# The sample heads' loads move from GpSimd's queue to ScalarE's in a two-layer decoder kernel

**Profile.** One profiled execution on the slowest core, in us unless ns is written; L12 is line 12 of the kernel. 1 busy time (PEld: TensorE's weight loads), 2 busy tenths in 40 slices (PEclk: granted clock), 3 DMA queues, 4 the chain that ended last, 5 costly groups with the idle time before them and its releaser, 6 DMA issues.

```text
span 2182.8 us, 38536 instructions
## 1 busy us (share of the span) xinstructions
PE 2073.6 (95%) x15443; PEld 1945.9 (89%) x15443; DVE 1335.9 (61%) x1964; ACT 847.2 (39%) x1175; POOL 209.2 (10%) x344
## 2 busy tenths in 40 slices
PE   7999999999999999999999999995999999999994
PEld 7998889999999999999988899994888888888873
DVE  5554457665555542345543666655788787888876
ACT  4311222543433222234122225433455555555644
POOL 0002231010000000000022310102000000000011
PEclk9999999999999999999999999997999999999996
DMA  4232238557222232222422384633677777787775
GB/s 177 81 116 84 91 103 283 171 180 282 93 89 96 87 97 93 92 88 79 119 86 79 128 278 151 189 99 120 214 241 243 239 249 247 225 262 238 241 263 165
DMA packets 108637, 352.37 MB, mean 161 GB/s; under 512 B 14168, under 2 KB 18328, under 8 KB 108248
## 3 DMA queue, kind: packets, MB, share of 16 engines
q1 hardware_dynamic: 87464, 278.46, 39.6%
q0 software_dynamic: 21056, 72.21, 10.0%
HBM read 304.80 MB, written 46.27 MB: 161 GB/s over the span
## 4 chain that ended last, share of the span: by engine, by line
PE 66%; DVE 14%; issue 7%; DMA 6%; ACT 6%; POOL 1%; ACTq 0%; SPq 0%; DVEq 0%; POOLq 0%
PE ps L1847 52%; PE ps L1841 7%; DVE w_lo L1135 6%; ACT w_hi L761 4%; DMA raw<-slabs 4%; PE ps L2151 3%; DVE gsum L1726 1%; PE ps L2153 1%; DVE usum L1737 1%; PE ps L2165 1%; DVE ma_parts L1767 1%; PE ps L2171 1%; DVE den L1365 1%; DVE yt L1762 0%; DMA mlstm_reciprocals<-den 0%
## 5 line engine op out<-in xcount | busy, mean ns | idle before, releaser
L1135 DVE TENSOR_TENSOR w_lo<-raw,w_hi 128x1024 fp32r<-128x1024 f32 x487 | 601.2, 1235 | 306.0 <-ACT w_hi L761 303.7
L761 ACT ACTIVATE w_hi<-raw 128x1024 fp32r<-128x1024 f32 x488 | 508.9, 1051 | 440.9 <-PE ps L1847 393.4
L1847 PE MATMUL ps<-h_hi,w_hi 128*128 128x260 f32 x2544 | 526.8, 288 | 21.7 <-DVE h_lo L1144 13.6
L1847 PE MATMUL ps<-h_hi,w_lo 128*128 128x260 f32 x2544 | 514.6, 284 | 0.0
L1847 PE MATMUL ps<-h_lo,w_hi 128*128 128x260 f32 x2544 | 513.9, 284 | 0.0
L1847 PEld LDWEIGHTS ps<-h_hi,w_hi 128*128 128x128 f32 x2544 | 396.9, 190 | 36.7 <-DVE w_lo L1135 22.0
L1847 PEld LDWEIGHTS ps<-h_hi,w_lo 128*128 128x128 f32 x2544 | 394.4, 189 | 0.0
L1847 PEld LDWEIGHTS ps<-h_lo,w_hi 128*128 128x128 f32 x2544 | 394.2, 190 | 0.0
L2151 PE MATMUL ps<-hg,w_hi 128*128 128x320 f32 x1408 | 375.3, 349 | 16.2 <-DVE w_lo L1135 12.9
L2153 PE MATMUL ps<-hg,w_lo 128*128 128x160 f32 x1408 | 334.8, 238 | 0.0
L2151 PEld LDWEIGHTS ps<-hg,w_hi 128*128 128x128 f32 x1408 | 266.2, 189 | 36.1 <-DVE w_lo L1135 24.0
(11 more groups left out here) (362 smaller groups left out, 2595.0 us busy)
## 6 DMA issues: line engine op xcount, KB each, us to landing
raw<-slabs SPq DMA_DIRECT2D x489, 512.0 KB, 4.2
gates_kept<-sq SPq DMA_DIRECT2D x64, 260.0 KB, 2.2
gs<-gates_kept POOLq DMA_DIRECT2D x64, 260.0 KB, 3.6
token_slots<-zeros POOLq DMA_DIRECT2D x1, 9600.0 KB, 34.7
rows_in<-token_slots POOLq DMA_DIRECT2D x9, 512.0 KB, 4.4
Cs<-ml_C POOLq DMA_DIRECT2D x8, 512.0 KB, 6.8
kb<-mlstm_key_query_rows POOLq DMA_DIRECT2D x8, 512.0 KB, 6.7
qb<-mlstm_key_query_rows POOLq DMA_DIRECT2D x8, 512.0 KB, 8.2
```

The lines of the kernel that those rows point to most:

```text
L761: nc.scalar.activation(w_hi[:, n % SPL], raw[:, place(n)], ACT.Copy).then_inc(hi_ready, 1)
L1135: tt_op(w_lo[:, n % SPL], raw[:, place(n)], w_hi[:, n % SPL].bitcast(F32), ALU.subtract).then_inc(lo_ready, 1)
L1847: ins = mm(out[:, hf], wgt_part[:, slot, tile], in_part[:, kk, HALF * hf:HALF * (hf + 1)], start=first and not ends and in_part is in_hi, ...
```

**Starting point.**

| | before |
|---|---|
| time, median of 3 | 2181.29 us (2179.46 to 2182.74) |
| profiled execution | 2184.47 us, its span 2182.8 us |
| TensorE matmul busy | 2073.6 us (95%) |
| VectorE busy | 1335.9 us (61%) |
| ScalarE busy | 847.2 us (39%) |
| GpSimd busy | 209.2 us (10%) |
| `Cs` loads, GpSimd | 8 of 512 KB, 6.8 us to landing |
| `kb` loads, GpSimd | 8 of 512 KB, 6.7 us to landing |
| `qb` loads, GpSimd | 8 of 512 KB, 8.2 us to landing |

**Computes.**

```python
# per sample token and head (DEC_BATCH 8, ML_HEADS 4, ML_DH 128)
C_new = w_c * C + w_s * outer(v, k)
n_new = w_c * n + w_s * k
h = (C_new @ q) / max(abs(n_new @ q), exp(-m))
```

**Patch.** ScalarE issues the loads of `Cs`, `kb` and `qb` instead of GpSimd, in the same program order as its fills, and takes over the waits that guard them. For heads 2 and 3 the three loads now come together, after the wait for the store of head h - 2; before, `kb` and `qb` were issued ahead of that wait. GpSimd keeps the stores.

```diff
 (GpSimd)
             pool.wait_ge(ml.sem, ml.after("h", H * l + H - 1))
             pool.wait_ge(st_C, 16 * H * (l + 1))
             pool.wait_ge(st_nm, 48 * (l + 1))
-            pool.wait_ge(kq_rows_stored, 16 * (l + 1))
-            def across(to, a, h, landed):
...
-            for h in range(2):
-                pool.dma_start(Cs[:, h], ml_C0[l, h]).then_inc(C_in[h], 16)
-                across(kb, 0, h, kb_in)
-                across(qb, 1, h, qb_in)
...
                 pool.wait_ge(ds.sem, ds.after("h", i))
                 pool.dma_start(C_s[l, h], Cs[:, h % 2]).then_inc(st_Cs, 16)
-                if h + 2 < H:
-                    across(kb, 0, h + 2, kb_in)
-                    across(qb, 1, h + 2, qb_in)
-                    pool.wait_ge(st_Cs, 16 * (i + 1))
-                    pool.dma_start(Cs[:, h % 2], ml_C0[l, h + 2]).then_inc(C_in[h % 2], 16)
 (ScalarE, end of mlstm)
+            def across(to, a, h, landed):
+                own = kq_rows[l, a, h].rearrange("b e -> (b e)").unsqueeze(0)
+                act.dma_start(to[:, h % 2].rearrange("p b e -> p (b e)"),
+                              own.to_broadcast([P, NS_TOK * P])).then_inc(landed[h % 2], 16)
+            def sample_head(h):
+                act.dma_start(Cs[:, h % 2], ml_C0[l, h]).then_inc(C_in[h % 2], 16)
+                across(kb, 0, h, kb_in)
+                across(qb, 1, h, qb_in)
+            act.wait_ge(kq_rows_stored, 16 * (l + 1))
+            act.wait_ge(ml.sem, ml.after("h", H * l + H - 1))
+            act.wait_ge(st_C, 16 * H * (l + 1))
+            act.wait_ge(st_nm, 48 * (l + 1))
+            sample_head(0)
+            sample_head(1)
             fill(2)
             for h in range(H):
                 fill(4)
+                if h + 2 < H:
+                    act.wait_ge(ds.sem, ds.after("h", H * l + h))
+                    act.wait_ge(st_Cs, 16 * (H * l + h + 1))
+                    sample_head(h + 2)
```

More of the change, by code:

```diff
@@ L644, in _ @@
             pool.wait_ge(st_nm, 48 * (l + 1))
-            pool.wait_ge(kq_rows_stored, 16 * (l + 1))
-            def across(to, a, h, landed):
-                own = kq_rows[l, a, h].rearrange("b e -> (b e)").unsqueeze(0)
-                pool.dma_start(to[:, h % 2].rearrange("p b e -> p (b e)"),
-                               own.to_broadcast([P, NS_TOK * P])).then_inc(landed[h % 2], 16)
-            for h in range(2):
-                pool.dma_start(Cs[:, h], ml_C0[l, h]).then_inc(C_in[h], 16)
-                across(kb, 0, h, kb_in)
-                across(qb, 1, h, qb_in)
             pool.wait_ge(sn.sem, sn.after("drec", l))
```

**Predicted.** TensorE, at one weight slab per 5.77 us, was taken to set the pace; 10 us of stalls plus 1 to 2 of head-norm wait, against 5 lost now, gave 6 to 7 us per layer, 13 in all: 2194 us, 2185 to 2205.

**After the run.** Change in run time: +0.85%.

| | before | after |
|---|---|---|
| time, median | 2180.38 us (4 runs, 2177.34 to 2182.74) | 2200.06 us (4 runs, 2193.65 to 2200.87) |
| profiled execution, span | 2182.8 us | 2191.9 us |
| layer 0, last pooling output on ScalarE to end of last sample head | 57.1 us | 65.1 us |
| layer 1, the same stretch | 55.6 us | 64.2 us |
| TensorE waiting for an eviction there, layers 0 and 1 | 2.1 and 1.9 us | 9.4 and 8.4 us |

The kernel became slower: ratio 1.0085, 95% interval 1.0061 to 1.0108, or 18.5 us (13 to 24). The two stretches that the change touches grew by 8.0 and 8.6 us, 16.6 together.

A forecast was written before the change was run, and what follows sets the result against it.

The forecast's parts named there:

- That the position on ScalarE, not the moved loads, would set the loss: Loads and waits stand ahead of a rounding in ScalarE's order; a waiting ScalarE stops TensorE within about one slab.
- Four stalls per layer of 2.4 to 2.7 us, 10 us in all: TensorE's late evictions: 2.5 and about 2.7 us at the first loads, about 2.4 us each for heads 2 and 3.
- The issue time, taken from SyncE's 0.43 us: Six load issues on ScalarE ahead of the rounding at 318.78, some 0.43 us each, as SyncE's take.
- That heads 2 and 3 wait for a store of 3.5 us: ScalarE awaits head h's end and store (3.5 us), issues three loads (1.3), then rounds: 8 us with split and eviction.
- That about 5 us of present loss per layer would go, and no slab at half speed come: VectorE's load waits, TensorE's 2.07 us stall and half-speed slab (about 2 us) in layer 0, and the head-norm wait, removed.
- The sum: Per layer 10 us of stalls plus 1 to 2 us head-norm wait, against 5 lost now: 6 to 7 us more.
- The rival of the forecast: Cheap issues on ScalarE, sooner landings in separate queues, roundings within slack: about 2175 us; chance of faster by over 0.2% 0.09.

**Why the forecast of a slower kernel was right, and where it was short.**

The main cause: ScalarE executes in order, and the change put waits for stores and load issues in front of the roundings (`w_hi`) that VectorE needs before it can split a slab and evict a finished PSUM output. TensorE stood 9.4 us in layer 0 and 8.4 us in layer 1 waiting for that eviction, against 2.1 and 1.9 before, and the kernel took 2200.06 us instead of 2180.38 (ratio 1.0085, 1.0061 to 1.0108, which is 18.5 us; the forecast was 13).

- **That the position on ScalarE, not the moved loads, would set the loss.** Right. With the waits alone on ScalarE and every load still on GpSimd the kernel took 2188.88 us, a little under half of the loss. With every load and wait on ScalarE but behind the roundings it took 2176.62 us, a little less than before.
- **Four stalls per layer of 2.4 to 2.7 us, 10 us in all.** Nearly right in sum, 9.4 and 8.4 us; single ones ran from 0.66 to 3.22 us. In layer 0, where a slab ran at half speed (granted clock 0.78 from 337.5 to 345.2 us), the next stall was short, 0.79 us, and in layer 1 one of 0.66 us followed such a slab: a slower TensorE waits less for the same late eviction.
- **The issue time, taken from SyncE's 0.43 us.** Right: ScalarE's took 0.33 to 0.52 us each, six of them with the gaps between 3.1 us where 2.6 was forecast.
- **That heads 2 and 3 wait for a store of 3.5 us.** The way was right, the size a little low: the stores took 3.9 and 4.8 us to land in layer 0, 3.5 and 4.0 in layer 1. (The forecast set 8 us against a slab of 5.77 and took 2.4 us for the difference, which is 2.2.) With only these heads moved the kernel was 11.3 us slower, with only heads 0 and 1 moved 4.8 us. The place of heads 0 and 1 costs less, at least in part because it also takes away a stall of before: in layer 0 it alone put stalls of 5.6 us in place of the 2.07, while heads 2 and 3 alone put 5.4 us beside a first stall of 1.92 that stayed.
- **That about 5 us of present loss per layer would go, and no slab at half speed come.** This is the largest term that was mis-sized. The sum took a half-speed slab of layer 0, 2 us, as gone, and put the clock after the new stalls at nothing. After the change both layers have such a slab:

```profile
315.85:372.93 57.08, 55.01 (x446) 54.83 (x445) 44.53 (x52) 10.24 (x10) 11.71 (x22) 0.97 0.79 269
317.43:382.51 65.08, 55.67 (x446) 54.97 (x445) 44.38 (x52) 9.99 (x10) 5.43 (x10) 0.97 0.69 236
...
1239.98:1295.60 55.62, 53.74 (x446) 53.38 (x445) 44.49 (x52) 10.25 (x10) 11.73 (x22) 1.00 0.80 275
1246.52:1310.69 64.17, 55.73 (x446) 55.03 (x445) 44.38 (x52) 9.89 (x10) 5.42 (x10) 0.97 0.71 239
```

  These are the stretches from the last pooling output on ScalarE to the end of the last sample head, of layer 0, then of layer 1, each before and after: us, busy time of TensorE, its weight load, VectorE, ScalarE and GpSimd, granted clock, share and GB/s of the transfers. For the same 446 groups TensorE takes 55.67 and 55.73 us after the change, where it took 53.74 at the full clock (layer 1 before). That is about 2 us per layer, 4 in all, which the sum did not have. Nor did layer 1 have 5 us to lose: before, it had 1.9 us of stalls, 2.4 us of waiting for ScalarE's `q` behind the last head, and no half-speed slab. Against that, the new stalls came out 2.2 us below the forecast over both layers.

The rival of the forecast, that cheap issues and quicker landings would save up to 6 us, needs the roundings to keep their place; where they did, the kernel was 4.8 us faster than before. These two stretches of the traces account for 16.6 of the 18.5 us: TensorE is idle 7.3 and 6.6 us longer in them, and takes 0.7 and 2.0 us more for the same work. The rest of the 18.5 us lies within the interval and was not traced to a place.

Of the queues, the Trainium skill says in "DMA: Bandwidth & Descriptors", "Issuing engines are not separate DMA queues", that transfers started by any engine run on the same 16 DMA engines, and that another issuer only saves sequencer time. No run here shows which DMA engines a transfer used. The landings fit in part: keys and queries landed 6.7 and 8.2 us after issue from GpSimd, and 6.8 and 8.7 us from ScalarE when issued behind the roundings, at nearly the same point of the work, but the states landed sooner, after 4.8 us instead of 6.8. In the change's own run states, keys and queries landed in 3.7, 4.8 and 6.7 us; the transfers ran at 236 against 269 GB/s over layer 0's stretch there, but that this is the reason was not tested.

**What to carry to other kernels.**

Before moving load issues to another engine, look at what stands behind them in that engine's order, and who waits for it: an engine that is busy 39% of the time can still be the one that must not wait. Put the issues behind the work that others need, and put a wait where its semaphore has normally been met; the same loads on the same queue then cost 18.5 us or save 4.8. A place at which a new wait replaces an old one costs less than its stalls, so look for what it takes away too.

**What the runs showed of the hardware.**

TensorE's granted clock did not follow from the length of the idle time before it alone. In the kernel after, a stall of 3.22 us in layer 0 was followed by full speed (granted clock 1.00 from 329.3 to 335.2 us) and the next, of 2.20 us, by 0.78; in layer 1 one of 3.12 us was followed by 0.70 (1258.3 to 1264.0 us). The kernel before had a stall of 2.07 us followed by 0.79 and one of 1.66 us followed by 1.00. With the waits alone on ScalarE, four stalls in layer 0 of 0.60 to 2.29 us left the clock at 1.00 throughout. A mean of 0.7 to 0.8 is a stretch partly at 1.2 GHz and partly at 2.4 GHz: behind the stall of 2.07 us it was 0.50 from 332.3 to 334.3 us and 1.00 from 336.3. A slab after such a fall took about 7.8 us instead of 5.77 (the kernel before, from 332.3 us), and with only heads 0 and 1 moved the clock was 0.50 from 1257.1 to 1263.1 us in layer 1, behind a stall of 3.00 us. So what a single stall costs is uncertain by 2 us or more.
